# Final norm of a decoder trunk in the last FFN block: other buffers, other engines, other order

## The edit

- `acc_of`: the norms of tiles 3, 4 and 0 of the last block get buffers 1, 3 (new) and 1; tile 2 and tile 1 stay on buffer 0.
- Tiles 3 and 4: ScalarE multiplies each chunk of X by its gain in place (`gains`) right after it has squared it, and GpSimd multiplies by the root (`final_norm`), where VectorE did both in one instruction. GpSimd's 16 multiplications stand at the end of its queue, behind the last weight load.
- Tile 2: VectorE still scales it, but two chunks at a time behind the adds of each step of tile 4.
- Tile 1: its sum stands behind the second chunk of tile 0's `down`, and its root ahead of the squares of tile 0.
- Tile 0: its squares start chunk by chunk as X is added; chunks 0 to 3 go through VectorE's adds (three of them), chunks 4 to 7 into a buffer `sql`, and TensorE sums the partial sum and the four squares with five float32 matmuls into one bank.

```diff
 def acc_of(key):
-    return 1 if key == ("n4", 0) else 2 if key[0] == "mem" else 0
+    return {("n4", 3): 1, ("n4", 4): 3, ("n4", 0): 1, ("mem", 0): 2}.get(key, 0)
...
+            def last_norm_sum(key):
+
+                n = norm_cols(key)[1]
+                b = bank_for("lnv", *key)
+                e.wait_ge(*S.at(adder(key), *key, 3))
+                e.matmul(out=bank(b)[:, 0:n], lhsT=onesf, rhs=acc[acc_of(key)][:, 0:n], start=True, stop=False)
+                for k in range(4, 8):
+                    e.wait_ge(*S.at("sq", *key, k))
+                    i = e.matmul(out=bank(b)[:, 0:n], lhsT=onesf, rhs=sql[:, k - 4, 0:n], start=False, stop=(k == 7))
+                i.then_inc(*S.up("sum", *key))
...
+                    if (bk, t, d) == (NBK - 1, 0, 1):
+                        norm_sum(("n4", 1))
...
             down(*pending)
-            norm_sum(("n4", 1))
-            norm_sum(("n4", 0))
+            last_norm_sum(("n4", 0))
...
+            def gains(t, ks):
+                c0, n = TILES[t]
+                for k in ks:
+                    x = X[:, k, c0:c0 + n]
+                    e.wait_ge(*S.at("sq", "n4", t, k))
+                    e.activation(out=x, in_=x, func=AF.Copy, scale=col(C_GFIN + k)).then_inc(*S.up("gained", t, k))
...
                             squares(("n4", FFN_TILES[i - 1]), 2 * j - 2, 2 * j, [("xf", bk, FFN_TILES[i - 1], 7)])
+                            if finals_on_gpsimd(FFN_TILES[i - 1]):
+                                gains(FFN_TILES[i - 1], range(2 * j - 2, 2 * j))
...
-            squares(("n4", 0), 0, 8, [("xf", NBK - 1, 0, 7)])
             norm_rstd(("n4", 1))
+            n = TILES[0][1]
+            for k in range(8):
+                e.wait_ge(*S.at("xf", NBK - 1, 0, k))
+                if k in (2, 3):
+                    e.wait_ge(*S.at("addv", "n4", 0, k - 1))
+                if k == 0:
+                    e.wait_ge(*S.at("addv", "n4", 1, 7))
+                if k == 4:
+                    e.wait_ge(*S.at("d_ps", NBK - 1, 1, 7))
+                e.activation(out=sq[:, k % 2, 0:n] if k < 4 else sql[:, k - 4, 0:n], in_=X[:, k, 0:n], func=AF.Square).then_inc(
+                    *S.up("sq", "n4", 0, k))
             norm_rstd(("n4", 0))
...
+        def final_norm(e, S, t, ks):
...
+                if finals_on_gpsimd(t):
+                    e.wait_ge(*S.at("gained", t, k))
+                    e.tensor_tensor(out=x, in0=x, in1=r, op=ALU.mult).then_inc(*S.up("yg", "n4", t, k))
...
-                if bk == NBK - 1 and j == 0 and t in (4, 1, 0):
-                    final(FFN_TILES[FFN_TILES.index(t) - 2])
...
+                if bk == NBK - 1 and j >= 1 and t == 4:
+                    final(2, range(2 * j - 2, 2 * j))
...
-            ffn_adds(*pending)
-            chunk_adds(e, S, ("n4", 0), 1, 8)
+            ffn_adds(*pending, range(3))
+            chunk_adds(e, S, ("n4", 0), 1, 2)
+            ffn_adds(*pending, range(3, 5))
+            chunk_adds(e, S, ("n4", 0), 2, 4)
+            ffn_adds(*pending, range(5, 8))
             final(1)
             final(0)
...
+            for t in (3, 4):
+                final_norm(e, S, t, range(8))
```

More of the change, by code:

```diff
@@ L147, in adder @@
         return "sums"
-    return "addg" if key == ("mem", 0) or key == ("n3", 2) or key[0] == "n2" and key[1] else "addv"
+    return "addg" if key in (("mem", 0), ("n3", 2)) or key[0] == "n2" and key[1] else "addv"
 def late(t):
@@ L156, in acc_of, with finals_on_gpsimd @@
 def acc_of(key):
-    return 1 if key == ("n4", 0) else 2 if key[0] == "mem" else 0
+    return {("n4", 3): 1, ("n4", 4): 3, ("n4", 0): 1, ("mem", 0): 2}.get(key, 0)
+def finals_on_gpsimd(t):
+    return t in (3, 4)
 def acc_before(key):
@@ L291, in build_program @@
         acc1 = buf(F + 53248, 2048, F32)
-        acc = (acc0, acc1, sm_)
+        acc3 = buf(F + 55296, 2048, F32)
+        acc = (acc0, acc1, sm_, acc3)
+        sql = buf(F + 18432, 4224, F32, "p (i x) -> p i x", i=4)
         late_scale = (pt[:, 0, 0:264], pt[:, 1, 0:264], r2)
@@ L1005, in chunk_adds @@
                             e.wait_ge(*S.at("sum", *before))
+                        elif before[0] == "n4":
+                            e.wait_ge(*S.at("yg" if finals_on_gpsimd(before[1]) else "h", *before, 7))
                         else:
@@ L1012, in chunk_adds @@
                                 op=ALU.add).then_inc(*S.up(name, *key, k))
+        def final_norm(e, S, t, ks):
+            c0, n = TILES[t]
+            r = acc[acc_of(("n4", t))][:, 0:n]
+            e.wait_ge(*S.at("rstd", "n4", t))
+            for k in ks:
+                x = X[:, k, c0:c0 + n]
+                if finals_on_gpsimd(t):
+                    e.wait_ge(*S.at("gained", t, k))
+                    e.tensor_tensor(out=x, in0=x, in1=r, op=ALU.mult).then_inc(*S.up("yg", "n4", t, k))
+                else:
+                    e.scalar_tensor_tensor(out=x, in0=x, scalar=col(C_GFIN + k), in1=r, op0=ALU.mult, op1=ALU.mult).then_inc(
+                        *S.up("h", "n4", t, k))
         def vector_program(e, S):
@@ L1082, in h3, with final @@
                 norm_rows(("n3", t), C_GFFN, lambda k: H[:, k, c0:c0 + n], ks=ks)
-            def final(t):
-                c0, n = TILES[t]
-                norm_rows(("n4", t), C_GFIN, lambda k: X[:, k, c0:c0 + n])
+            def final(t, ks=range(8)):
+                final_norm(e, S, t, ks)
             def glu(t, j):
@@ L1158, in value_adds, with ffn_adds @@
                     e.tensor_tensor(out=x, in0=x, in1=bank(B_("xa", at, d)), op=ALU.add).then_inc(*S.up("xa", at, d))
-            def ffn_adds(bk, t):
+            def ffn_adds(bk, t, ds=range(8)):
                 c0, n = TILES[t]
-                for d in range(8):
+                for d in ds:
                     e.wait_ge(*S.at("d_ps", bk, t, d))
@@ L1654, in sync_program @@
                 c0, n = TILES[t]
-                e.wait_ge(*S.at("h", "n4", t, 3))
+                e.wait_ge(*S.at("yg" if finals_on_gpsimd(t) else "h", "n4", t, 3))
                 e.dma_start(out=y_d[:, 0:4, c0:c0 + n], in_=X[:, 0:4, c0:c0 + n]).then_inc(*S.dma("y_store"))
-                e.wait_ge(*S.at("h", "n4", t, 7))
+                e.wait_ge(*S.at("yg" if finals_on_gpsimd(t) else "h", "n4", t, 7))
                 e.dma_start(out=y_d[:, 4:8, c0:c0 + n], in_=X[:, 4:8, c0:c0 + n]).then_inc(*S.dma("y_store"))
```

## The computation

```python
def rmsnorm(x, g):
    xf = x.astype(jnp.float32)
    y = xf * lax.rsqrt(jnp.mean(xf * xf, axis=-1, keepdims=True) + EPS)
    return (y * g.astype(jnp.float32)).astype(x.dtype)

h = rmsnorm(x, g_ffn)
x = x + (jax.nn.silu(h @ w_gate) * (h @ w_up)) @ w_down     # 1024 -> 2816 -> 1024
...
y_prompt = rmsnorm(xp, g_final)
y_sample = rmsnorm(xs, g_final)
```

## Baseline

| | us |
|---|---|
| median of 3 runs (range) | 988.5 (987.2 to 990.42) |
| the profiled execution's own time | 994.1 |
| its span on the slowest core (core 1) | 992.6 |
| spans of the eight cores | 975.4 to 992.6 |
| TensorE busy, share of the span | 872.2, 88% |
| VectorE, ScalarE, GpSimd busy | 481.7, 345.1, 200.6 |

### Its profile

One profiled execution on the slowest core, in us unless ns is written; L12 is line 12 of the kernel. 1 busy time (PEld: TensorE's weight loads), 2 busy tenths in 40 slices (PEclk: granted clock), 3 DMA queues, 4 the chain that ended last, 5 costly groups with the idle time before them and its releaser, 6 DMA issues.

```text
span 992.6 us, 15682 instructions; the slowest of 8 cores (975.4 to 992.6 us)
## 1 busy us (share of the span) xinstructions
PE 872.2 (88%) x5358; PEld 465.1 (47%) x5358; DVE 481.7 (49%) x902; ACT 345.1 (35%) x670; POOL 200.6 (20%) x242
## 2 busy tenths in 40 slices
PE   3767687799998698999899798999999999999973
PEld 1524235344554244444344366544585447644552
DVE  2356564726676365465535243333332334246666
ACT  2433575536636536535422131110111110123442
POOL 1060878544514224401101100100001000000000
PEclk9888898899899899999999999999999999999977
DMA  6893928073699824337734970620006200002222
GB/s 128 178 228 113 143 39 175 2 118 62 126 157 162 151 44 86 51 55 130 127 49 80 151 127 1 113 47 1 1 2 100 60 1 1 1 1 86 85 86 87
DMA packets 35612, 83.16 MB, mean 84 GB/s; under 512 B 3664, under 2 KB 20304, under 8 KB 34640
## 3 DMA queue, kind: packets, MB, share of 16 engines
q0 software_dynamic: 10368, 49.98, 29.9%
q1 hardware_dynamic: 25168, 32.20, 14.0%
HBM read 111.13 MB, written 12.12 MB: 124 GB/s over the span
## 4 chain that ended last, share of the span: by engine, by line
PE 68%; DVE 9%; DMA 8%; ACT 6%; issue 5%; POOL 2%; SPq 1%; DVEq 0%; ACTq 0%; POOLq 0%
PE ps L338 62%; DVE arena L1021 3%; DMA arena<-x 3%; DVE arena L1011 2%; PE ps L372 2%; POOL arena L1011 2%; DMA v_out<-arena 1%; DMA arena<-w_in 1%; PE ps L407 1%; ACT arena L716 1%; DMA arena<-ck 1%; ACT arena L832 1%; PE ps L351 1%; DMA arena<-cv 1%; ACT L729 1%
## 5 line engine op out<-in xcount | busy, mean ns | idle before, releaser
L338 PE MATMUL ps<-arena 128*128 128x512 bf16 (+3 forms) x4184 | 761.9, 343 | 36.8 <-DVE arena L1110 11.8
L338 PEld LDWEIGHTS ps<-arena 128*128 128x128 bf16 x4184 | 405.2, 100 | 384.3 <-issue 86.4
L1330 DVE TENSOR_TENSOR arena<-ps,arena 128x512 bf16<-128x512 f32 (+1 forms) x110 | 64.3, 586 | 214.7 <-PE ps L338 192.7
L963 ACT ACTIVATE arena<-ps 128x512 f32<-128x512 f32 (+1 forms) x110 | 56.1, 513 | 321.5 <-PE ps L338 321.1
L716 ACT ACTIVATE arena<-arena 128x512 f32<-128x512 f32 (+2 forms) x160 | 83.8, 553 | 105.8 <-DVE arena L1011 47.2
L1165 DVE TENSOR_TENSOR arena<-arena,ps 128x512 f32<-128x512 f32 (+1 forms) x160 | 91.5, 583 | 53.8 <-PE ps L338 50.9
L1021 DVE SCALAR_TENSOR_TENSOR arena<-arena 128x512 bf16<-128x512 f32 (+4 forms) x104 | 67.2, 712 | 21.9 <-ACT arena L732 21.9
L1011 DVE TENSOR_TENSOR arena<-arena 128x512 f32<-128x512 f32 (+1 forms) x91 | 60.9, 670 | 34.6 <-ACT arena L716 25.6
L372 PE MATMUL ps<-arena 128*128 128x512 bf16 (+1 forms) x160 | 40.5, 393 | 20.2 <-DVE arena L1110 6.7
L1011 POOL TENSOR_TENSOR arena<-arena 128x512 f32<-128x512 f32 (+1 forms) x35 | 42.1, 1203 | 68.9 <-ACT arena L716 55.5
L1490 POOL DMA_DIRECT2D arena<-w_ffn x22 | 11.7, 547 | 215.5 <-PE ps L338 206.0
(11 more groups left out here) (121 smaller groups left out, 478.3 us busy)
## 6 DMA issues: line engine op xcount, KB each, us to landing
arena<-w_ffn POOLq DMA_DIRECT2D x22, 768.0 KB, 13.0
arena<-arena SPq DMA_DIRECT2D x32, 270.0 KB, 12.8
arena<-ck POOLq DMA_DIRECT2D x16, 512.0 KB, 6.4
arena<-cv POOLq DMA_DIRECT2D x16, 512.0 KB, 6.4
y<-arena SPq DMA_DIRECT2D x6, 1024.0 KB, 4.2
arena<-x SPq DMA_DIRECT2D x4, 1024.0 KB, 13.6
arena<-w_in POOLq DMA_DIRECT2D x6, 512.0 KB, 11.0
arena<-x SPq DMA_DIRECT2D x2, 1056.0 KB, 15.0
```

The costliest lines, as they stand in the source:

```text
L338: ins = e.matmul(out=out, lhsT=l, rhs=r, start=(i == 0), stop=(i == n - 1))
L963: e.activation(out=fsg[:, i_step % 2, 0:n], in_=bank(B_("silu", bk, t, j))[:, 0:n], func=AF.Silu).then_inc(*S.up("silu", bk, t, j))
L1330: e.tensor_tensor(out=inter[i_tile % 2][:, j, 0:n], in0=bank(B_("inter", bk, t, j))[:, 0:n], in1=fsg[:, i_step % 2, 0:n], op=ALU.mult).the ...
```

## Timing with the edit

The kernel now needs 0.56% less time.

| | before | changed | ratio [95% interval] |
|---|---|---|---|
| median of ten runs, us | 988.44 | 983.49 | 0.9944 [0.9925, 0.9963] |
| profiled execution, us | 994.1 | 985.2 | |
| its span on the slowest core, us | 992.6 (core 1) | 983.7 (core 2) | |
| from tile 2's sum to VectorE's end, mean of eight cores, us | 88.9 | 82.7 | |

The changed kernel is faster by 0.56%, some 5.5 us of 988; 980.5 was forecast, and 977.0 to 984.8 as the range. In two of the ten runs of the changed kernel (1051.2 and 1089.1 us) four cores ran at a lower granted clock; the median holds them, the ratio leaves them out.

What follows compares the result with a forecast made beforehand. TensorE, 68% of the chain of waits, was taken to bound the kernel, with its waits for VectorE and the tail. VectorE ending at 980.8 instead of 988.97, 8.2 us earlier, scaled to a median of 980.5 us, range 977 to 984.8.

Steps and rivals of the forecast that it cites:

- Tiles 2 and 3, and the gains: Ahead of tile 4's sum: two 0.4 us waits go, six gains at 0.70 us eat the earlier start; gain 0.
- ScalarE's rival: Tile 1's steps: Copy with a scale needs its own table loads, 7.7 us until tile 4's sum; 988 us, chance 0.05.
- The wait for VectorE behind tile 1's `down`: 3.66 us ahead of tile 0's steps: goes, TensorE keeps the upper clock, last `down` starts at 963.3 instead of 970.00.
- Sharing: Beside GpSimd's products, sums of tile 1's squares lengthen; 1.5 us (0 to 2.5), so the last `down` starts at 964.8.
- The rival's price: Full lock: each of tile 1's sums waits out a whole GpSimd product, about 4 us instead of 1.5; 983 us, chance 0.20.
- The clock ahead of the last `down`: Last 40 matmuls at the upper clock, 4.66 us plus 0.5 for tile 1's sum, ending at 970.0.
- the other case: Clock falls ahead of the last `down`: its 40 matmuls take 8.8 us instead of 4.66; 983 us, chance 0.10.
- The tail: Behind the last `down` matmul VectorE's 16 multiplications bound it: 10.0 us for 14.3, end 980.0 to 981.7, taken as 980.8.
- From one core to the median: Profiled execution 994.1 would become 985.9; that factor of 0.992 was applied to the median of 988.5, giving 980.5.

Runs made afterwards that it cites:

- fourth experiment: Changed kernel with ScalarE's gains of tile 4 moved into tile 0's first step, behind tile 4's sum; tile 2's sum to VectorE's end 79.7 us, ratio to before 0.9916.
- third experiment: Changed kernel without GpSimd's eight products of tile 4; tile 2's sum to VectorE's end 79.2 us, ratio to before 0.9905.
- fifth kernel: Changed kernel with tile 4's gains late and its chunks 5 to 7 multiplied by VectorE in the tail; 76.9 us, ratio to before 0.9919.
- eighth experiment: Changed kernel plus sixteen unused matmuls ahead of the last `down` and sixteen ahead of tile 0's sum; 80.1 us, ratio to before 0.9902.
- the ninth: Kernel before plus 24 unused matmuls ahead of the last chunk of tile 1's `down`; 86.7 us, ratio to before 0.9990.
- seventh experiment: Changed kernel with tile 1's sum sharing tile 4's buffer, so its first add waits for GpSimd's last product; 83.7 us, ratio to before 0.9942.

## Review

### Why the prediction was right, and where it was not

The time came 3 us above the forecast and inside its range. Point by point, in us behind tile 2's sum; the forecast's times are on before's slowest core, so 899.19 is taken off.

| step | forecast | measured |
|---|---|---|
| tile 4's sum starts | 48.7 | 48.3 |
| last `down` starts | 65.6 | 65.3 |
| its last matmul ends | 70.8 | 71.9 |
| VectorE ends | 81.6 | 82.7 |
| tail behind the last matmul | 10.8 | 10.9 |

**Tiles 2 and 3, and the gains.** Right: 0.66 us apiece for 0.70, no table load for them, and tile 4's sum held by ScalarE's chain. The fourth experiment shows that this holds 1.7 us, which the gains take from the earlier start. ScalarE's rival is refuted by the same rows.

**The wait for VectorE behind tile 1's `down`.** Gone, and no clock fell there. With the earlier trace rows as the pattern the last `down` should start at 963.3 - 899.19 = 64.1 without sharing; the third experiment gave 63.4 to 63.7.

**Sharing.** Right in which operations it touches, and nearly in size: 1.6 to 1.9 us for the 1.5 taken, within its 0 to 2.5. Four adds were longer by 0.37 to 0.72 us apiece, 2.2 in sum, for the 0.18 to 0.50 read from the earlier trace rows. The mechanism is the rival's: GpSimd's products shut the adds out, as each add ends 0.28 to 0.30 us behind the product that was running. The rival's price was wrong. It let each add wait out a whole product and wanted the start at 68.2 on this clock; it came at 65.3, since these adds met their products midway. In the fifth kernel one add began as a product had just begun (945.93 and 945.90 on core 3) and did wait out nearly all of it, 1.52 us for 0.43. So that the forecast's 1.5 came out near has luck in it: it was carried over from rows whose adds met their products elsewhere. The Trainium skill's rule ("SBUF — State Buffer", "Who interferes with whom") agrees with the trace in both: an exclusive lock, for adds with two SBUF inputs and not for products with a PSUM input. That an add waits out a whole product each time does not follow from it.

**The clock ahead of the last `down`: the step that missed.** The forecast let the last 40 matmuls run at the upper clock behind a wait of "near 2.3 us" and gave the other case 0.10. The wait was 2.76 us on the slowest core and 2.62 to 2.78 on all, and the clock fell on all eight: ten matmuls took 2.36 for 1.28 us, tile 1's sum 1.02 for 0.61, and the last matmul ended 1.1 us late. The rival had the mechanism and overrated it, with all 40 at the lower level (8.8 us, end at 84.1 on this clock): by 966 the clock was back. So it came out between the forecast and the rival, 1.1 us from the one and 1.4 from the other. The eighth experiment shows the whole of it, with the square sums, as 2.6 us.

**The tail.** Right in sum, 10.9 for 10.8, and in its parts but one. VectorE was to multiply without a break, or wait for tile 0's root if the clock fell; it waited 1.01 us behind square sums at the lower clock. The piecewise order gains, together with tile 1's earlier sum; half the squares on TensorE gave tenths at the lower clock.

**From one core to the median.** Likely a second mis-sized term, but not shown. The forecast took 8.2 us off the profiled execution's slowest core and carried them over as a factor. On that core 7.1 came. But its 89.8 us were the upper end of before's cores, which lost between nothing and 2.9 us to the clock behind tile 1's `down`; over the eight the mean went from 88.9 to 82.7, 6.2 us. The ratio says 5.5 (3.7 to 7.4), which holds 6.2 and 7.1 alike. Nor does a stretch always come back whole in the time: the fifth's is 12.0 us shorter for 8.0 by the ratio (4.6 to 11.4), the ninth's 2.2 for 1.0 (-0.8 to 2.8). The time goes by the core that ends last, and when a core reaches the block varies by more than these gains; why so much is missing in the fifth stays open.

### What to carry to other kernels

A wait that is removed gives its own length and the clock behind it; the new longest wait then pays the same price, so ask of every wait that is left what runs behind it, and price that at both levels. Work that is taken from a busy engine is best put where both its inputs and its new neighbours are idle, or in a gap of its own: here eight products on GpSimd cost 3.3 us beside VectorE's adds, while five there and three in a gap of VectorE lengthened a single add, on three cores of eight. When cores differ, count a change on all of them: here the slowest one's stretch won 7.1 us and the mean 6.2. And compare two experiments only from a point up to which their kernels do the same, or the clock levels of one execution are taken for the edit's work.

### What the runs showed of the hardware that was not expected

- A 128x264 add with both inputs on chip (0.43 us alone) that comes while a GpSimd product runs ends 0.28 to 0.30 us behind that product, on all eight cores (32 adds in the changed kernel). It can lose a few tenths (0.37) or nearly a whole product (1.09 us in the fifth kernel).
- A wait costs less than its length: adds that stood still for 4.60 us until GpSimd was done cost the block 1.0 us more than sharing did, 1.9 where the clock behind was as in the changed kernel (seventh experiment).
- GpSimd loses too: eight products took 10.45 us beside the adds and 9.86 without them.
- The length of a wait alone does not tell the level behind it. In the fifth kernel the wait ahead of the square sums was 2.41 us on all eight cores; the sums took 1.94 us on five and 3.13 to 3.62 on three. The five are those on which the clock had fallen before, inside the 104 matmuls behind tile 4's sum (13.53 us for 11.86 on the three), and that sum stood behind a wait of 1.91 to 1.93 us on all eight. What sets the level stays open.
- TensorE's idle time is worth filling: twice sixteen matmuls without use, 1.96 us each time and inside waits, gave back 2.6 us; 24 in before's wait gave 2.2 (eighth and ninth experiments).
